# Reordering the decay block of an RWKV-7 layer: all sigmoids ahead of the exponentials, bonus sums copied by ScalarE and multiplied in the scan by GpSimd

## The diff under test

ScalarE now takes the sigmoids of all twelve units first (with the key factors of the first two tiles between and behind them), and then the exponentials of all twelve; the key factors of the third tile come after the first tile's exponentials. A dummy sigmoid at the end of the input projection sets the sigmoid table. The chunk-end exponentials and the sign changes of the first columns are taken for four pairs in one instruction. VectorE takes all cumulative sums ahead of all scalings and no longer multiplies the bonus sums by the values: ScalarE copies the sums out of PSUM between its exponentials, and GpSimd multiplies them by the values at the start of the scan. The bias addition moves from the start of the scan to its last four iterations. On TensorE the low-rank product now comes ahead of each key broadcast, and modulation comes after all rates, interleaved with the bonus sums.

```diff
@@ -1490,6 +1490,7 @@
                     evac(n, t)
                     if n >= N_QKV:
                         attention(slot(n, t))
+            act.activation(k.es[0], k.es[0], ACT.Sigmoid)
             act.wait_ge(last_mm, 1)
             act.copy(k.last_rows[0:9 * UC, :], k.psum[7][0:9 * UC, 0:P]).then_inc(last_done, 1)
 
@@ -1631,7 +1632,7 @@
     log_d = k.at("log_d", R1_AT + 3 * PAIRS * TB, [P, PAIRS, T])
     keep, w2a2, ada = k.keep, k.w2a2, k.gates
     head_rk = k.at("head_rk", R2_AT + TB + 4 * RW, [P, PAIRS, P])
-    turned = k.psum[6][:, 256:512]
+    turned = k.psum[5][:, 0:256]
     lora_mm, rates_done, back_mm, kk_done, kf_done = (
         k.sem(f"pr_{n}") for n in ("lora_mm", "rates_done", "back_mm", "kk_done", "kf_done"))
     sum_done, exp_done, b_done, bonus_in, bonus_mm, bonus_done, scaled = (
@@ -1685,7 +1686,7 @@
 
             def modulation(n):
                 if n:
-                    pe.wait_ge(ada.added, n)
+                    pe.wait_ge(ada.rows, n)
                 for s in range(4 * n, 4 * n + 4):
                     ada.product(pe, s % 4, s % 3, s // 3 + 1)
 
@@ -1701,24 +1702,20 @@
                     pe.wait_ge(bonus_done, i - 1)
                 pe.matmul(bonus_bank(i), head_rk[:, m], cut(k.bon, m, t), start=True, stop=True).then_inc(bonus_mm, 1)
 
-            back(0)
             pe.wait_ge(k.lora_in, 32)
             for i in range(NU):
                 lora(i)
-                if 1 <= i < PAIRS:
+                if i < PAIRS:
                     back(i)
-                if i == 5:
-                    ada.turn(pe, 0, turned)
-                if i in (4, 8):
-                    modulation(i // 4 - 1)
-            ada.turn(pe, 1, turned)
-            modulation(2)
             pe.wait_ge(rates_done, 2 * NU)
+            modulation(0)
             pe.wait_ge(rk_done, 1)
             for i in range(NU):
                 bonus(i)
-                if i == 5:
-                    ada.turn(pe, 2, turned)
+                if i in (1, 5, 9):
+                    ada.turn(pe, i // 4, turned)
+                if i in (1, 5):
+                    modulation(i // 4 + 1)
 
         @block.scalar
         def _(act):
@@ -1731,11 +1728,11 @@
                 act.activation(cut(k.bb, m, t), lora_bank(2 * i + 1)[:, 0:n], ACT.Sigmoid, bias=k.p2("rwkv_a0", m)
                                ).then_inc(rates_done, 1)
 
-            def key_factor(i):
-                t, m = UNITS[i]
-                act.wait_ge(rates_done, 2 * i + 2)
-                act.activation(cut(k.bon, m, t), cut(k.bb, m, t), ACT.Identity, scale=k.p2("rwkv_k_a", m),
-                               bias=k.one_ka[:, m:m + 1]).then_inc(kf_done, 1)
+            def key_factors(t):
+                act.wait_ge(rates_done, 2 * PAIRS * (t + 1))
+                for m in range(PAIRS):
+                    act.activation(cut(k.bon, m, t), cut(k.bb, m, t), ACT.Identity, scale=k.p2("rwkv_k_a", m),
+                                   bias=k.one_ka[:, m:m + 1]).then_inc(kf_done, 1)
 
             def exps(i):
                 t, m = UNITS[i]
@@ -1744,30 +1741,46 @@
                     act.wait_ge(scaled, i - 1)
                 else:
                     act.wait_ge(kk_done, NU)
+                act.activation(prd_bank(i), cut(log_d, m, t), ACT.Exp, scale=-C)
+                act.activation(inv_bank(i), cut(log_d, m, t), ACT.Exp, scale=C).then_inc(exp_done, 1)
+
+            def chunk_ends(t):
+
                 a = UTILES[t][0]
                 for at, (n0, n1, step) in zip((a // HD, NP_TOK // HD), spans(t)):
-                    act.activation(k.p_end[:, m, at:at + (n1 - n0) // step], log_d[:, m, a + n0 + step - 1:a + n1:step],
+                    act.activation(k.p_end[:, :, at:at + (n1 - n0) // step], log_d[:, :, a + n0 + step - 1:a + n1:step],
                                    ACT.Exp, scale=-C)
-                act.activation(prd_bank(i), cut(log_d, m, t), ACT.Exp, scale=-C)
-                act.activation(inv_bank(i), cut(log_d, m, t), ACT.Exp, scale=C).then_inc(exp_done, 1)
-
-            def first_columns(i):
-
+
+            def first_columns(t):
+
+                a = UTILES[t][0]
+                act.wait_ge(b_done, PAIRS * (t + 1))
+                for n0, n1, step in spans(t):
+                    starts = k.aa[:, :, a + n0:a + n1:step]
+                    act.activation(starts, starts, ACT.Copy, scale=-1.0)
+
+            def bonus(i):
                 t, m = UNITS[i]
-                a, n = UTILES[t]
-                act.wait_ge(b_done, i + 1)
-                for n0, n1, step in spans(t):
-                    starts = k.aa[:, m, a + n0:a + n1:step]
-                    act.activation(starts, starts, ACT.Copy, scale=-1.0)
-
+                act.wait_ge(bonus_mm, i + 1)
+                act.copy(cut(k.bon, m, t), bonus_bank(i)).then_inc(bonus_done, 1)
+
+            for i in range(PAIRS):
+                rates(i)
+            key_factors(0)
+            for i in range(PAIRS, NU):
+                rates(i)
+            key_factors(1)
             for t in range(NT_U):
                 for m in range(PAIRS):
-                    rates(PAIRS * t + m)
-                for m in range(PAIRS):
-                    key_factor(PAIRS * t + m)
-                for m in range(PAIRS):
                     exps(PAIRS * t + m)
-                    first_columns(PAIRS * t + m)
+                    if t:
+                        bonus(PAIRS * (t - 1) + m)
+                chunk_ends(t)
+                first_columns(t)
+                if t == 0:
+                    key_factors(2)
+            for m in range(PAIRS):
+                bonus(PAIRS * (NT_U - 1) + m)
 
         @block.vector
         def _(dve):
@@ -1799,50 +1812,40 @@
                 dve.tensor_tensor(kz, kz, inv_bank(i), ALU.mult)
                 dve.tensor_tensor(r, r, prd_bank(i), ALU.mult).then_inc(scaled, 1)
 
-            def bonus(i):
-                t, m = UNITS[i]
-                dve.wait_ge(bonus_mm, i + 1)
-                dve.tensor_tensor(cut(k.bon, m, t), bonus_bank(i), cut(k.u, 8 + m, t), ALU.mult).then_inc(bonus_done, 1)
-
-            def modulation(n):
-                ada.add(dve, n, 6 + n, turned)
-                if n:
-                    finish_mods(dve, k, 6 + n)
-
             for m in range(PAIRS):
                 ins = dve.tensor_scalar(head_rk[:, m], k.c("head_sum"), k.p2("rwkv_r_k", m), None, ALU.mult)
             ins.then_inc(rk_done, 1)
+            dve.wait_ge(k.keep_in, 16)
             for m in range(PAIRS):
                 keys(m)
-                if m == 0:
-                    dve.wait_ge(k.keep_in, 16)
                 log_sum(m)
+            for i in range(PAIRS, NU):
+                log_sum(i)
+            for i in range(NU):
+                scale(i)
+                if i in (2, 7, 11):
+                    ada.copy(dve, i // 4)
+                if i in (4, 9, 11):
+                    n = i // 4 - (i < 11)
+                    ada.add(dve, n, 6 + n, turned)
+                    if n:
+                        finish_mods(dve, k, 6 + n)
+
+        @block.gpsimd
+        def _(pool):
             for t in range(NT_U):
                 for m in range(PAIRS):
-                    scale(PAIRS * t + m)
-                ada.copy(dve, t)
-                if t + 1 < NT_U:
-                    for m in range(PAIRS):
-                        log_sum(PAIRS * (t + 1) + m)
-                    modulation(t)
-                if t >= 1:
-                    for m in range(PAIRS):
-                        bonus(PAIRS * (t - 1) + m)
-                        if t == 2 and m == 0:
-                            modulation(2)
-            for m in range(PAIRS):
-                bonus(PAIRS * (NT_U - 1) + m)
-
-        @block.gpsimd
-        def _(pool):
-            for i, (t, m) in enumerate(UNITS):
-                b, kz = cut(k.bb, m, t), cut(k.u, 4 + m, t)
-                pool.wait_ge(kk_done, NT_U * m + t + 1)
-                pool.wait_ge(kf_done, i + 1)
-                pool.tensor_tensor(b, b, cut(k.aa, m, t), ALU.mult).then_inc(b_done, 1)
-                pool.tensor_tensor(kz, kz, cut(k.bon, m, t), ALU.mult)
-                pool.drain()
-                pool.tensor_tensor(cut(k.bon, m, t), cut(k.u, m, t), kz, ALU.mult).then_inc(bonus_in, 1)
+                    pool.wait_ge(kk_done, NT_U * m + t + 1)
+                    pool.wait_ge(rates_done, 2 * (PAIRS * t + m) + 2)
+                    pool.wait_ge(kf_done, PAIRS * t + m + 1)
+                    b = cut(k.bb, m, t)
+                    pool.tensor_tensor(b, b, cut(k.aa, m, t), ALU.mult).then_inc(b_done, 1)
+                for m in range(PAIRS):
+                    kz = cut(k.u, 4 + m, t)
+                    pool.wait_ge(kf_done, PAIRS * t + m + 1)
+                    pool.tensor_tensor(kz, kz, cut(k.bon, m, t), ALU.mult)
+                    pool.drain()
+                    pool.tensor_tensor(cut(k.bon, m, t), cut(k.u, m, t), kz, ALU.mult).then_inc(bonus_in, 1)
 
 
```

(13 more changed lines are left out.)

## What the kernel has to compute

```python
def rwkv7_heads(u, u_prev, S0, lw):
    ...
    z = u + (u_shift - u) * lw['mu_shift']
    r, k, v, zw, za, zg = jnp.split(z, RWKV_SPLITS, axis=-1)
    w_log = -jax.nn.softplus(-(lw['rwkv_w0'] + jnp.tanh(zw) @ lw['rwkv_w2'])) - 0.5
    decay = jnp.exp(-jnp.exp(w_log.astype(f32)))
    a = jax.nn.sigmoid(lw['rwkv_a0'] + za @ lw['rwkv_a2'])
    g = jax.nn.sigmoid(zg) @ lw['rwkv_g2']
    kk = heads(k * lw['rwkv_k_k'])
    kk = kk * lax.rsqrt(jnp.maximum(jnp.sum(kk * kk, axis=-1, keepdims=True), 1e-24))
    k = k * (1 + (a - 1) * lw['rwkv_k_a'])
    ...
    seq = tuple(t.transpose(1, 0, 2, 3) for t in (rh, dh, kh, vh, -kk, kk * ah))
    S_new, o = lax.scan(wkv7_step, S0.astype(f32), seq)
    ...
    o = o * lw['ln_x_w'].astype(f32) + lw['ln_x_b'].astype(f32)
    bonus = jnp.sum(rh * kh * lw['rwkv_r_k'].astype(f32), axis=-1, keepdims=True) * vh
    o = (o + bonus.reshape(B, T, RWKV_WIDTH)) * g.astype(f32)
    return o.astype(u.dtype), S_new
```

## Baseline

| stretch of the span (us) | TensorE busy | VectorE busy | ScalarE busy | GpSimd busy | granted clock |
|---|---|---|---|---|---|
| whole span | 2460.2 | 1130.4 | 390.6 | 495.5 | 0.964 |
| 1208 to 1220 | 9.12 | 5.59 | 4.15 | 0.00 | 0.54 |
| 1220 to 1240 | 16.48 | 14.95 | 13.24 | 12.16 | 0.59 |
| 1240 to 1260 | 13.03 | 12.14 | 14.43 | 11.70 | 0.67 |
| 1260 to 1275 | 12.54 | 3.73 | 6.96 | 10.12 | 0.65 |
| 1275 to 1290 | 8.29 | 11.76 | 2.47 | 0.00 | 0.77 |
| 1296 to 1590 (scan) | 277.11 | 174.46 | 44.04 | 20.93 | 0.99 |

### Its profile

How to read it: one execution, slowest core, us unless ns; L and a number is a source line. 1 busy time by engine, 2 the same in 40 slices (tenths; PEclk the granted TensorE clock), 3 DMA queues, 4 the chain that set the end, 5 groups by cost and what they waited for, 6 DMA issues and landing times. The chain is left out here.

```text
span 2581.0 us, 51930 instructions
## 1 busy us (share of the span) xinstructions
PE 2460.2 (95%) x22194; PEld 2330.8 (90%) x22194; DVE 1130.4 (44%) x2521; ACT 390.6 (15%) x894; POOL 495.5 (19%) x232
## 2 busy tenths in 40 slices
PE   6999999999999899999699999989999999999996
PEld 4999999999999798886399986879999999999995
DVE  4533434443333554343565654227344444433335
ACT  4100000000000414344511113122000000000003
POOL 3321212212211231110500004324122122112100
PEclk8999999999999899998699999899999999999997
DMA  8223211111110231011310002211110111111102
GB/s 322 82 99 107 79 58 50 49 49 49 40 41 17 87 101 37 25 34 63 147 24 4 4 4 69 78 43 63 50 49 18 47 49 49 49 49 49 33 0 78
DMA packets 160617, 151.19 MB, mean 59 GB/s; under 512 B 21472, under 2 KB 141969, under 8 KB 160072
## 3 DMA queue, kind: packets, MB, share of 16 engines
q1 hardware_dynamic: 159944, 146.75, 18.0%
q10 hardware_dynamic: 144, 2.23, 0.2%
q0 software_dynamic: 384, 0.07, 0.0%
HBM read 137.98 MB, written 11.34 MB: 58 GB/s over the span
## 5 line engine op out<-in xcount | busy, mean ns | idle before, releaser
L475 PE MATMUL bank<-hh,f_up_hi 128*128 128x364 f32 (+1 forms) x2112 | 697.3, 330 | 11.9 <-ACT hh L415 9.4
L477 PE MATMUL bank<-hh,f_up_lo 128*128 128x364 f32 (+1 forms) x2112 | 695.3, 329 | 0.0
L476 PE MATMUL bank<-hl,f_up_hi 128*128 128x364 f32 (+1 forms) x2112 | 695.3, 329 | 0.0
L475 PEld LDWEIGHTS bank<-hh,f_up_hi 128*128 128x128 f32 x2112 | 398.0, 188 | 18.1 <-issue 17.7
L923 DVE TENSOR_TENSOR f_prod<-f_silu,bank 128x364 f32<-128x364 f32 x132 | 70.2, 532 | 778.2 <-PE bank L477 778.2
L476 PEld LDWEIGHTS bank<-hl,f_up_hi 128*128 128x128 f32 x2112 | 398.1, 189 | 0.0
L490 DVE SCALAR_TENSOR_TENSOR x<-bank,mods,x 128x364 f32<-128x364 f32 (+2 forms) x552 | 310.3, 572 | 200.2 <-PE bank L477 185.5
L477 PEld LDWEIGHTS bank<-hh,f_up_lo 128*128 128x128 f32 x2112 | 398.0, 188 | 0.0
L757 POOL TENSOR_TENSOR f_up_lo<-f_up_raw,f_up_hi 128x2048 fp32r<-128x2048 f32 x44 | 203.1, 4616 | 817.4 <-DVE f_up_hi L910 817.4
L475 PE MATMUL bank<-f_a_hi,f_dn_hi 128*128 128x364 f32 (+1 forms) x1056 | 347.7, 329 | 0.0
L477 PE MATMUL bank<-f_a_hi,f_dn_lo 128*128 128x364 f32 (+1 forms) x1056 | 347.2, 329 | 0.0
(11 more groups left out here) (349 smaller groups left out, 2810.6 us busy)
## 6 DMA issues: line engine op xcount, KB each, us to landing
f_up_raw<-in_ffn_w_gu SPq DMA_DIRECT2D x88, 512.0 KB, 5.1
f_dn_raw<-in_ffn_w_down SPq DMA_DIRECT2D x22, 1024.0 KB, 7.7
ada<-in_w_ada SPq DMA_DIRECT2D x12, 1024.0 KB, 16.4
late<-in_w_ada SPq DMA_DIRECT2D x12, 1024.0 KB, 5.0
gates<-in_w_ada SPq DMA_DIRECT2D x12, 1024.0 KB, 6.6
w_in_raw<-in_w_in SPq DMA_DIRECT2D x16, 512.0 KB
x_in<-in_x_prompt SPq DMA_DIRECT2D x8, 512.0 KB, 8.0
out_y_prompt<-y_rows SPq DMA_DIRECT2D x8, 512.0 KB, 2.6
```

Source lines behind the costliest of these rows:

```text
L475: pe.matmul(out, wh, rh, start=(n == 0), stop=False)
L476: pe.matmul(out, wh, rl, start=False, stop=False)
L477: ins = pe.matmul(out, wl, rh, start=False, stop=(n == last))
```

## Measured

Run time stayed within half a per cent, down by 0.17%.

The changed kernel took 2576.39 us, the median of 20 runs (2572.16 to 2581.32); the kernel before took 2580.61 us in 20 runs beside it (2578.93 to 2581.55). The ratio is 0.9983, with a 95% interval of 0.9976 to 0.9990: a small gain of 4.2 us by the medians.

What follows compares the result with a forecast made beforehand. The prediction took the decay block as a chain with no engine full and the kernel as serial around it, so block savings reach the end. Sum: 2580.3 - 12 + 0.7 = 2569 us, range 2565 to 2575.

Steps and rivals of the forecast that it cites:

- the 0.7 us for GpSimd's products in the scan: At the scan's start, GpSimd's four products, about 2.8 us each, overlap VectorE and cost the kernel 0.7 us.
- The decay block: The chain through ScalarE, VectorE, GpSimd and TensorE before the scan, 1210.7 to 1289.9 us, was to end 12 us earlier.
- The four table loads that went: In the decay block, four of six table loads removed, 1.28 us each, 5.1 us in all.
- Two stalls of ScalarE's in-order bonus copies behind modulation: In the decay block, bonus copies between exponentials wait for modulation twice, 7 to 8 us together; last scaling near 1273.5 us.
- Moving the bias away from the scan's start: At the scan's start, this brings nothing, since ScalarE's first copy waited for TensorE anyway.
- its sentence on the slower side: Both stalls reach 8.2 us, holding exponentials; scan loses 3 us to GpSimd's traffic: about 2586 us. Slower by over 0.2%: 0.03.

## Looking back

### Why the prediction missed

The prediction said 2569 us, with 2565 to 2575 as its range. The measured 2576.39 us lies above. One term of the sum was mis-sized, the 0.7 us for GpSimd's products in the scan, and it carries 5.8 of the 7.4 us between forecast and measurement.

**The decay block: right in its path and close in sum, in part by luck.** The prediction had the low-rank products of the twelve units end near 1237 us, the first exponential at 1240.5, the last scaling at 1273.5, the last copies at 1278, and the block's end 12 us earlier. The trace shows 1236.1, 1240.41, 1274.8, 1277.1 and 12.75 us. Of the block's 79.4 us, 65.95 are left.

- The four table loads that went, 5.1 us by their durations, were on the path. (Six loads stood in the block; one is left there, and one stands at the end of the stage ahead.) With four loads put back by two small exponentials the block took 72.8 us and the kernel 2582.55 us, against 2580.46 us for the kernel before beside it, so the whole gain was gone. The Trainium skill, "ScalarE: Activation LUTs", section "What ACT_TABLE_LOAD costs", says that a load takes about 1283 ns, and this trace agrees (1.28 us each). It adds about 1380 ns of drain to each switch; here four switches delayed the first exponential by 6.2 us in all, 0.4 of it the small exponentials, which leaves 1.45 us a switch, and the measurement decides.
- Two stalls of ScalarE's in-order bonus copies behind modulation were predicted at 7 to 8 us together. They idled VectorE for 5.28 and 4.36 us, 9.6 together, so this term was too small by some 2 us. That the sum was close all the same is luck: without the stalls the last scaling would have ended at 1265.1 us, where the prediction had 1266, and the last copies came 2.4 us behind it, where it had 4.5. While modulation ran late and bunched, from 1240 to 1260 us, the DMA engines were busy for 0.96 of the time at 359 GB/s, where they had 0.59 at 224 GB/s in that stretch before. With two of the three modulation vectors left out the two waits vanished, the block was 6.7 us shorter and the kernel took 2570.83 us; it was not 9.6 us shorter, as VectorE then waited 1.00 us for GpSimd once and the last copies came 3.7 us behind the last scaling instead of 2.4.
- Moving the bias away from the scan's start was predicted to bring nothing. With the bias moved and the products left out, the first state update (VectorE's first addition into the recurrent state) came 37.3 us after the scan's first matmul, the same as before the change, so it brought nothing.

**GpSimd's products in the scan: the step that failed.** The prediction took 0.7 us for them, as if they ran beside VectorE almost free. They cost some 6.5 us. This is the main cause of the measured outcome: the decay block ended 12.75 us earlier, and the products took half of that back. Three measurements are behind it: with the products left out, the kernel took 2569.43 us, 6.4 less than the changed kernel beside it (2575.82); with the old block and the new scan it took 2588.34 us, 6.5 more than the kernel before beside it by the medians and 5.2 (2.8 to 7.5) by the ratio; and with each product cut into eight, the same work and a GpSimd that was busy for longer, it took 2572.60 us, 3.2 less than the changed kernel.

How the 6.5 us arise can be read off the scan's first steps. A VectorE operation that takes both inputs from SBUF waits until the GpSimd product in flight has ended. Three such operations, of 0.42, 0.42 and 0.43 us, took 1.57, 2.69 and 2.21 us, 5.2 us more together, while those with an input in PSUM kept their 0.41. The three slow ones ended 0.28 us behind the ends of the second, third and fourth product, which leaves little doubt of what they waited for. TensorE's next products take their results, so it waited 4.59 us, where it had waited 0.92. It came out of that wait at a granted clock of 0.51, that is the lower of its two levels, 1.2 GHz, after 1.00, and its groups of 16 matmuls took 1.06 us for 0.63 until 1295 us: another 1.4 us. 5.2 and 1.4 make the 6.6 us by which the first state update moved away from the scan's first matmul, 43.9 us for 37.3.

The Trainium skill, "SBUF — State Buffer", section "Who interferes with whom", states this rule: a VectorE instruction with two SBUF inputs contends with a GpSimd instruction that reads SBUF, and "only the shared port pair causes contention, and it's an exclusive lock". With that rule the traces agree: the delay went by the length of one GpSimd instruction, up to 2.27 us with products of 2.5 us and up to 0.27 us with pieces of 0.47, and not by the time for which both engines were busy.

The trace of before had a hint. A GpSimd product of 1.00 us took 1.46 there, and a running sum of VectorE 1.23 for 0.95, where the two overlapped:

```profile
1226.17 1.23 DVE L1784 TENSOR_TENSOR_SCAN log_d<-keep,log_d 128x384 f32<-128x384 f32 x1
```

```profile
1226.74 1.46 POOL L1845 TENSOR_TENSOR bon<-u 128x384 f32<-128x384 f32 x1
```

The prediction gave no working for its 0.7 us, set against four products of 2.8 us by its own estimate (2.5 us by the trace). It should have asked which VectorE operations on the critical path would wait for such an instruction. It named the right danger in its sentence on the slower side, "3 us to GpSimd's traffic", at half of the size.

**What stays open.** The block and the scan together give 12.75 - 6.6, a gain of about 6 us, as the two spans (6.6) and the repeated timing (2575.82 to 2581.82 us) show. The 20 runs gave 4.2 us by the medians (2.6 to 6.2 by the ratio's interval); the profiled execution of the kernel before was itself 2.2 us above its median. With 6.5 for 0.7 us the forecast would have been 2574.8 us, at the upper end of its range; the 1.6 us from there to 2576.39 are not explained by any run. The changed kernel's runs spread over 9 us, and so did those of the kernel before beside the experiments (2578.75 to 2588.03). The scan's start differed by only 0.9 us between two executions of the changed kernel (43.9 and 44.8 us to the first state update). The block's first product started anywhere from 1209.72 to 1212.29 us in the eight profiled executions, so that up to 2.6 us of difference come from the stages ahead of the change; where the rest of the spread lies was not found.

### What to carry to other kernels

A product moved to GpSimd is not free because GpSimd is idle: list the VectorE operations with two SBUF inputs that run beside it, and if one of them is on the path, expect each to wait for what is left of a whole GpSimd instruction (here up to 2.27 us for a 0.42 us operation). Cutting such work into short instructions gave back 3.2 of the 6.4 us here. Putting it where VectorE reads PSUM or idles would be the other way; no run here tried it, but the VectorE operations that read PSUM were not slowed (0.41 us). And price a stall of TensorE with the slower matmuls behind it, 1.4 us on top of 5.2 in this case.

### What the runs showed of the hardware beyond this

- In the block, with GpSimd and VectorE both busy, each slowed the other: VectorE's running sums took 1.55 us in the median for 0.95, and GpSimd's products 1.64 us at most for 1.00. Nothing on the path waited for them: the last running sum ended at 1240.19 us, and the first scaling, at 1241.35 us, waited for ScalarE's exponentials. So this cost nothing.
- Thirty-two products of 136 columns took GpSimd 14.91 us where four of 1,088 took 10.17, and the kernel was still 3.2 us faster.
- TensorE's groups of 16 took 1.07 us behind its 2.01 us wait with the products in pieces, and 0.63 us behind the 0.89 us wait at the same place with the products left out. The first of these stretches had a granted clock of 0.66, the second of 1.00.
